# Two attentions of a hybrid layer run as one sequence of steps, with PSUM banks set aside

## The diff under test

The differential and the memory steps are written in one loop, the memory's lagging by 4 steps (layer 0) or 2 (layer 1). Score banks come from pools that are claimed ahead (four for the differential scores, one for the memory scores, then two for the first groups of the recurrence's linear), which leaves three in the common turn. The groups 0 and 1 of `L_hg` are issued inside the loop. The norm of the differential output comes behind the loop. The memory units start as soon as the queries of their head are there. On ScalarE the copies of the linears come one step later (`lag`), and one cast comes after the copies of the turned keys. The probabilities and statistics of the memory attention have storage of their own.

```diff
--- before.py
+++ after.py
@@ -2231,14 +2231,13 @@
                 self.nk = sum(x.shape[1] for x in keys(0)) // 128
 
             def stats(self, i):
-                return st[:, (i % 4) * 8:(i % 4) * 8 + 8]
+                return stm[:, (i % 4) * 8:(i % 4) * 8 + 8]
 
         def scores_pe(pe, A, i):
             for j, kap in enumerate(A.keys(i)):
-                b = bank.take("s", A.name, i, j)
+                b = bank.take_in("s", "s", A.name, i, j)
                 pe.wait_ge(*bank.free("s", A.name, i, j))
-                for done in A.ready:
-                    pe.wait_ge(*done)
+                pe.wait_ge(*A.ready(i))
                 pe.matmul(PS[b][:, 0:kap.shape[1]], A.q(i), kap, True, True).then_inc(*att.pe.up("scores", A.name, i, j))
 
         def exp_v(dve, A, i):
@@ -2353,7 +2352,8 @@
         mq = [buf(10752, 3, 512)[:, j, :] for j in range(3)] + [buf(26624, 512)]
         mk = buf(24576, 4, 256)
         mv = buf(25600, 2, 512)
-        PM, PTM = buf(0, 2, 256), buf(512, 2, 256)
+        PM, PTM = (T[:, x, :].rearrange("p (a b) -> p a b", a=2) for x in range(2))
+        stm = sm[:, 0:32]
 
         def tok_pe(pe, l, ready):
             for g in L_tok[l].groups:
@@ -2374,11 +2374,11 @@
                     act.wait_ge(*split.pe.at("used", g.last))
                     act.copy((qt, kt_, vt)[g.key][:, t, :], ps(L_tok[l].name, g.key, t)[:, :]).then_inc(
                         *bank.emptied((L_tok[l].name, g.key, t), da.a, "tok", l, g.key, t))
-            cast_to(act, g.last + 3)
             for h in range(4):
                 act.wait_ge(*da.pe.at("turn", l, h, 1))
                 act.copy(kT2[:, h, :], ps("qk", l, h, 1)[:, :]).then_inc(
                     *bank.emptied(("qk", l, h, 1), da.a, "turned", l, h))
+            cast_to(act, g.last + 3)
             act.wait_ge(*da.v.at("lam sums", l))
             act.activation(sm[:, 76:78], sm[:, 76:78], ACT.Exp).then_inc(*da.a.up("lam", l))
 
@@ -2418,7 +2418,7 @@
             h, c = i // 4, (i % 4) * 128
             if stage == 0:
                 for d in range(2):
-                    b = bank.take("ds", l, i, d)
+                    b = bank.take_in("ds", "ds", l, i, d)
                     pe.wait_ge(*bank.free("ds", l, i, d))
                     pe.wait_ge(*da.a.at("turned", l, 3))
                     pe.wait_ge(*da.v.at("turned", l, 3))
@@ -2530,6 +2530,9 @@
             for g in L_mq[l].groups:
                 linear_pe(pe, L_mq[l], lambda g: [(hx, S, ready)], groups=[g])
                 yield
+            for g in L_hg[l].groups[0:2]:
+                unit_pe(pe, L_hg[l], g, g.units[0], [(hx, S, ready)], [bank.take_in("first", L_hg[l].name, g.key, 0)])
+                yield
 
         def mem_a(act, l):
             if l == 0:
@@ -2540,16 +2543,28 @@
                 act.wait_ge(*split.pe.at("used", g.last))
                 act.copy(mq[g.key - 12], ps(L_mq[l].name, g.key, 0)[:, :]).then_inc(
                     *bank.emptied((L_mq[l].name, g.key, 0), mem.a, "mq", l, g.key))
+                if g is L_mq[l].groups[-1]:
+                    cast_to(act, g.last + 3)
                 yield
 
-        def diff(run, beside, stages=(4, 3, 2, 1, 0)):
-
-
-            for t in range(20):
+        def attentions(l, own, memory, beside, stages, later, lag=False, end=lambda: None):
+
+
+            slots, late = ((0, 2, 6, 10, 14, 17, 20), 4) if l == 0 else ((0, 4, 8, 12, 17, 19), 2)
+            for t in range(late + 19):
+                if t - 1 in slots and lag and t > 1:
+                    next(beside, None)
                 for stage in stages:
                     if 0 <= t - stage < 16:
-                        run(stage, t - stage)
-                if t % 4 == 0:
+                        own(stage, t - stage)
+                if t == 1 and lag:
+                    next(beside, None)
+                if t == 16:
+                    end()
+                for stage in later:
+                    if 0 <= t - late - stage < 16:
+                        memory(stage, t - late - stage)
+                if t in slots and not lag:
                     next(beside, None)
             last_of(beside)
 
@@ -2559,16 +2574,7 @@
             return Attention(f"m{l}", lambda i: mq[i // 4][:, (i % 4) * 128:(i % 4) * 128 + 128],
                              lambda i: [mk[:, i // 4, :]], lambda i, j: mv[:, j, (i // 4) * 128:(i // 4) * 128 + 128],
                              128 ** -0.5, lambda i: MIXX[:, i % 4, (i // 4) * 128:(i // 4) * 128 + 128], 128, PM, PTM,
-                             [mem.a.at("mq", l, 15)])
-
-        def memory(run, beside, stages=(3, 2, 1, 0)):
-
-            for t in range(19):
-                for stage in stages:
-                    if 0 <= t - stage < 16:
-                        run(stage, t - stage)
-                next(beside, None)
-            last_of(beside)
+                             lambda i: mem.a.at("mq", l, 12 + i // 4))
 
         def da_norm_v(dve, l):
 
@@ -2697,7 +2703,7 @@
                 hg.v.mark("totals", l, n)
 
         def recur_in_pe(pe, l, ready):
-            linear_pe(pe, L_hg[l], lambda g: [(hx, S, ready)])
+            linear_pe(pe, L_hg[l], lambda g: [(hx, S, ready)], groups=L_hg[l].groups[2:])
 
         def recur_in_a(act, l):
             bounds_a(act, l)
@@ -3103,9 +3109,15 @@
             for l in range(2):
                 ready = parts_done(ins_of[l].name, [ins_of[l]], 0, True)
                 tok_pe(pe, l, ready)
-                diff(lambda stage, i: da_pe(pe, l, stage, i), mem_pe(pe, l, ready))
                 A = mem_attention(l)
-                memory(lambda stage, i: (scores_pe, Nothing(), turn_pe, values_pe)[stage](pe, A, i), iter(()))
+                bank.claim("ds", 4)
+                bank.claim("s", 1)
+                attentions(l, lambda stage, i: da_pe(pe, l, stage, i),
+                           lambda stage, i: (scores_pe, Nothing(), turn_pe, values_pe)[stage](pe, A, i),
+                           mem_pe(pe, l, ready), (4, 3, 0), (3, 2, 0), False,
+                           lambda: [bank.release("ds"), bank.claim("first", 2)])
+                bank.release("s")
+                bank.release("first")
                 recur_in_pe(pe, l, ready)
                 hv = hv_pe(pe, l, ready)
                 recurrence(lambda at: [next(hv) for _ in range(HV_TILES[at])], lambda h: equal_pe(pe, l, h), lambda lev, h: level_pe(pe, l, lev, h),
@@ -3160,10 +3172,10 @@
             ln_v(dve, ln_in)
             for l in range(2):
                 tok_v(dve, l)
-                diff(lambda stage, i: da_v(dve, l, stage, i), iter(()), (1, 2))
                 A = mem_attention(l)
-                memory(lambda stage, i: (Nothing(), exp_v, turn_v, values_v)[stage](dve, A, i), da_norm_v(dve, l),
-                       (1, 3))
+                attentions(l, lambda stage, i: da_v(dve, l, stage, i),
+                           lambda stage, i: (Nothing(), exp_v, turn_v, values_v)[stage](dve, A, i), iter(()), (1, 2), (1, 3))
+                last_of(da_norm_v(dve, l))
                 recur_in_v(dve, l)
                 none_ = Nothing()
                 recurrence(lambda at: hv_v(dve, l, at), lambda h: keys_v(dve, l, 0, h), lambda lev, h: level_v(dve, l, lev, h), lambda h: gain_v(dve, l, h), none_,
@@ -3221,10 +3233,10 @@
             ln_a(act, ln_in, lambda: mem_keys_a(act, 0))
             for l in range(2):
                 tok_a(act, l)
-                diff(lambda stage, i: da_a(act, l, stage, i), mem_a(act, l))
                 A = mem_attention(l)
-                memory(lambda stage, i: (Nothing(), exp_a, turn_a, Nothing())[stage](act, A, i), iter(()))
-                cast_to(act, L_mq[l].groups[-1].last + 3)
+                attentions(l, lambda stage, i: da_a(act, l, stage, i),
+                           lambda stage, i: (Nothing(), exp_a, turn_a, Nothing())[stage](act, A, i), mem_a(act, l),
+                           (4, 3, 1), (2, 1), True)
                 recur_in_a(act, l)
                 recurrence(lambda at: hv_a(act, l, at), lambda h: equal_a(act, l, h), lambda lev, h: level_a(act, l, lev, h),
                            lambda h: far_a(act, l, h), lambda h: recur_out_a(act, l, h),
```

## What the kernel has to compute

```python
# hybrid_layer, per layer; 4 heads each
proj = x @ w_in
...
s = einsum('bqhcd,bkhcd->bhcqk', qi, k); p = softmax(s)          # differential: 512 keys, two halves of 64
a = p[:, :, 0] - lam * p[:, :, 1]
da_o = rms_norm(einsum('bhqk,bkhv->bqhv', a, v), da_norm_g) * (1.0 - lam_init)
...
# recurrence: gates of hg_q, hg_ff, hg_fb (12 groups of 128 columns of w_in), then a chunked scan
...
s = einsum('bqhd,bmhd->bhqm', q * 128 ** -0.5, mk)                # memory: 256 keys
mx_o = einsum('bhqm,bmhd->bqhd', softmax(s), mv)
mix = concatenate([da_o, hg_o, mx_o], -1) @ w_out
```

## Where the time went without the edit

| | before |
|---|---|
| median of three runs | 3365.29 us (3361.67 to 3366.26) |
| the profiled execution | 3366.22 us, span 3364.4 us |
| TensorE busy / VectorE / ScalarE / GpSimd | 96% / 42% / 39% / 42% |
| first differential score, layers 0 and 1 | 1806.85, 2628.2 us |
| first matmul of the recurrence's linear, layers 0 and 1 | 1920.72, 2729.67 us |
| values of the memory (layer 0 only), TensorE | 14.00 us |
| roots in the norm, first to last instruction | 1897.88 to 1900.13 us |
| cast of the fourth group's weights, layer 0 | 1928.31 us, 1.04 us long |

### Profiler output for the unedited kernel

The page is one execution under the profiler, slowest core; times in us unless marked ns, Lnnn a source line. Parts: engine busy times, 40 slices in busy tenths (PEclk is TensorE's granted clock), DMA queues, the critical chain, the costliest instruction groups (busy, mean ns, idle before and its releaser), DMA issues.

```text
span 3364.4 us, 40474 instructions
## 1 busy us (share of the span) xinstructions
PE 3241.5 (96%) x16396; PEld 2581.4 (77%) x16396; DVE 1424.0 (42%) x2554; ACT 1304.0 (39%) x2312; POOL 1399.6 (42%) x788
## 2 busy tenths in 40 slices
PE   7999999999998999999999999999999989999998
PEld 4865888888874556788886688888887668878886
DVE  5657231222237773321224677242322659334142
ACT  4222331322245665432333534343333543444243
POOL 2224422222253445444462145644455226554446
PEclk9999999999999999999999999999999999999999
DMA  6144233121122001323232020423233111122321
GB/s 251 55 166 182 76 107 113 51 69 64 51 91 74 13 13 51 133 81 113 81 120 76 31 73 6 155 85 97 97 91 113 51 51 49 52 88 83 112 81 57
DMA packets 85638, 286.09 MB, mean 85 GB/s; under 512 B 9771, under 2 KB 10347, under 8 KB 84940
## 3 DMA queue, kind: packets, MB, share of 16 engines
q1 hardware_dynamic: 85452, 283.50, 25.5%
HBM read 281.37 MB, written 2.10 MB: 84 GB/s over the span
## 4 chain that ended last, share of the span: by engine, by line
PE 85%; DVE 10%; ACT 2%; issue 1%; DMA 1%; POOL 1%; SPq 0%; DVEq 0%; ACTq 0%
PE ps L477 21%; PE ps L480 21%; PE ps L478 21%; PE ps L2021 2%; PE ps L517 2%; PE ps L518 2%; PE ps L519 2%; DVE T L2822 1%; PE ps L2091 1%; PE ps L455 1%; PE ps L2425 1%; PE ps L2439 1%; PE ps L456 1%; PE ps L457 1%; PE ps L2923 1%
## 5 line engine op out<-in xcount | busy, mean ns | idle before, releaser
L429 POOL TENSOR_TENSOR WL<-ring,WH 128x1024 fp32r<-128x1024 f32 (+2 forms) x443 | 960.8, 2172 | 1516.0 <-ACT WH L420 1515.6
L477 PE MATMUL ps<-HX,WH 128*128 128x512 f32 x1768 | 695.4, 393 | 2.6 <-POOL WL L429 2.6
L480 PE MATMUL ps<-HX,WL 128*128 128x512 f32 x1768 | 692.1, 391 | 0.0
L478 PE MATMUL ps<-HX,WH 128*128 128x512 f32 x1768 | 690.5, 391 | 0.0
L420 ACT CAST WH<-ring 128x1024 fp32r<-128x1024 f32 (+2 forms) x443 | 420.2, 950 | 371.0 <-PE ps L480 312.9
L477 PE MATMUL ps<-FR,WH 128*128 128x512 f32 x1120 | 419.0, 374 | 0.3 <-DVE FR L3017 0.3
L478 PE MATMUL ps<-FR,WH 128*128 128x512 f32 x1120 | 409.6, 373 | 0.0
L477 PEld LDWEIGHTS ps<-HX,WH 128*128 128x128 f32 x1768 | 332.4, 188 | 82.2 <-issue 7.4
L480 PE MATMUL ps<-FR,WL 128*128 128x512 f32 x1120 | 389.3, 373 | 0.0
L480 PEld LDWEIGHTS ps<-HX,WL 128*128 128x128 f32 x1768 | 333.7, 189 | 50.0
L478 PEld LDWEIGHTS ps<-HX,WH 128*128 128x128 f32 x1768 | 332.8, 188 | 48.9
(11 more groups left out here) (391 smaller groups left out, 5094.2 us busy)
## 6 DMA issues: line engine op xcount, KB each, us to landing
ring<-in_w_mod SPq DMA_DIRECT2D x96, 512.0 KB, 6.4
ring<-in_ffn_w_up SPq DMA_DIRECT2D x88, 512.0 KB, 3.4
ring<-in_w_up SPq DMA_DIRECT2D x88, 512.0 KB, 3.4
ring<-in_w_in_tok SPq DMA_DIRECT2D x40, 512.0 KB, 3.6
ring<-in_w_in_feat SPq DMA_DIRECT2D x32, 512.0 KB, 3.4
ring<-in_ffn_w_down SPq DMA_DIRECT2D x32, 384.0 KB, 3.1
ring<-in_w_out SPq DMA_DIRECT2D x32, 384.0 KB, 3.1
ring<-in_w_down SPq DMA_DIRECT2D x32, 384.0 KB, 3.1
```

What stands on the lines that cost most here:

```text
L429: pool.tensor_tensor(WL[:, p % SPLITS, 0:n], ring.ap(r), WH[:, p % SPLITS, 0:n], ALU.subtract).then_inc(*ring.frees(r, split.g, "low", p))
L477: pe.matmul(o, high, xh, first, False)
L478: pe.matmul(o, high, xl, False, False)
L480: m = pe.matmul(PS[bs[i]][:, 0:N], low, get(k)[0], False, last)
```

## Measured

The kernel now needs 1.1% more time.

| | before | changed |
|---|---|---|
| median of four runs | 3365.72 us | 3401.80 us (3397.77 to 3404.78) |
| the profiled execution | 3366.22 us, span 3364.4 | 3397.77 us, span 3395.9 |
| ratio, 95% interval | | 1.0112 [1.0099, 1.0124] |
| first score to the third group of the recurrence's linear, layers 0 and 1 | 124.9, 112.4 us | 125.6, 115.6 us |
| third group to fourth group | 5.4, 5.4 us | 20.9, 20.9 us |

The account below looks back on a forecast made before the run. TensorE was taken to bound the stretch; each layer loses 6 to 7 us because the fourth group starts later. 3365 + 13, less about 1 for earlier first exponentials, gives 3377 us, range 3366 to 3388.

Parts of the forecast that it names:

- TensorE bounds the stretch: Both attentions and the linear's two moved groups: TensorE's own work sets the time, 110 and 96 us in the two layers.
- The merged sequence ends after 116 and 104 us: Overlapped attentions, layers 0 and 1: TensorE's own 110 and 96 us plus 6 and 7.5 us.
- the supplement: Merged sequence: 6 and 7.5 us added to TensorE's work for start, last latencies and coupling through three free banks.
- The fourth group of the recurrence's linear starts 20.7 us after the attention's last matmul: Behind the merged sequence: one group, 5.4 us, is all TensorE has meanwhile, so it idles about 15 us.
- The terms as listed: Chain before the fourth group: norm 12 us, bounds 3, table load 1.3, one activation, cast 1.05, low part 2.4.
- Each layer loses 6 to 7 us to the fourth group: Fourth group's start after the first score: 136.7 and 124.7 us instead of 130.2 and 117.8; TensorE's later work absorbs nothing.
- The strongest way to the other side: Merged sequence packs without the added 6 and 7.5 us, chain behind it 2 us shorter: about 3360 us; no separate chance.

## Review

### Why the direction was right and the size wrong

The change made the kernel 36 us slower, 3365.7 to 3401.8 us; 3377 us was predicted, with a range up to 3388. The cause has two parts, and each was taken away alone. The larger: the memory attention has one PSUM bank for its scores, so TensorE waits for ScalarE 15 times a layer, 31 us in all, in the sequence into which the two attentions were merged: with a second bank the kernel took 3363.5 us, 38 less than the changed kernel. The other: the norm of the differential output now runs behind the sequence, with ScalarE's casts of the next weights behind the norm: with four casts put ahead of it the kernel took 3373.9 us, 28 less, and with the norm left out 3374.2 us. With the second bank and the casts ahead together it took 3334.9 us, 30 us below the kernel before: the overlap does gain, and the two losses ate more than it gained.

- **TensorE bounds the stretch, and overlapping the attentions removes its idle time.** Right. The prediction gave TensorE's own work as 110 and 96 us for the two layers. With two score banks the merged sequence takes 108.0 and 95.3 us, of which TensorE is idle 0.9 and 1.9. Before, the same work took 124.9 and 112.4, with 10.6 and 11.4 idle. The rest of the gain is busy time, part of it clock: before, the granted clock was 0.97 over either stretch, and with two score banks 1.00.
- **The merged sequence ends after 116 and 104 us, with 6 and 7.5 us for start, last latencies and coupling through three free banks. This is the step that failed.** It took 125.6 and 115.6 us, so the supplement was 15.6 and 19.6 us and not 6 and 7.5. It was also put on the wrong banks. Three common banks are not what costs: with only two left, and two for the memory scores, the sequence was 17.6 and 20.3 us shorter. What costs is the single score bank: TensorE's next memory score must wait for the memory exponential, and that stands in ScalarE's order behind a copy, two differential exponentials of 0.69 us each and another copy. A step is 4.88 us with one bank and 3.82 with two. The loop could be added up ahead of the run, once the order of ScalarE's steps was written down beside TensorE's. The trace of before gives, as an estimate, some 2.2 us for score, values and transposes on TensorE and some 2.8 us for ScalarE's two copies and three exponentials, 5.0 together. The prediction added up TensorE's work alone. The two misses, 9.6 and 11.6 us, 1.6 us of the second being a slow clock, are 21 of the 25 us that the prediction was off. The Trainium skill, "Perfetto Trace Analysis", section "Optimizing Tensor Performance", says that independent matmul groups should rotate through different PSUM banks so that the emptying of one overlaps the matmuls of the next; the trace agrees, 4.88 against 3.82 us. By the Trainium skill, "PSUM — Partial Sum Buffer", section "PSUM bank collisions raise a hardware error", engines have to be kept apart by bank and quadrant and not by address, so two halves of one bank would be no way out; no run here shows that.
- **The fourth group of the recurrence's linear starts 20.7 us after the attention's last matmul, and TensorE idles about 15.** Right: 20.9 us and 15.2, in both layers. (The terms as listed, with 0.6 us for the activation, add up to 20.4.) Leaving the norm out brings the idle time down to 2.9 us, so 12.3 of it are the norm's.
- **Each layer loses 6 to 7 us to the fourth group, and nothing behind absorbs it.** The size follows from the failed step: the fourth group came 16.2 and 18.6 us later relative to the first score. That nothing behind absorbs it is nearly right: from the fourth group of layer 0 to the first score of layer 1 TensorE took 691.1 us before and 690.9 after, and from the fourth group of layer 1 to the end 618.3 and 615.0, with a granted clock of 0.98 and 0.99. The spans of these two executions lie 31.5 us apart, the medians 36.
- **Not in the sum at all:** TensorE's granted clock after its idle 15 us. It was 0.54 and 0.61 from 1940 to 1950 and from 1950 to 1960 us, and the fourth group's first weights started 1.45, 1.28, 1.28 and 0.87 us apart instead of 0.68 in layer 0, about 2.2 us, and about 1.5 in layer 1. The granted clock from 1954 to 1957 us was 0.50, the lower of the two levels, 1.2 against 2.4 GHz. The Trainium skill, "TensorE: Matmul & The Clock Gate", Part 1, says that the clock gate follows how busy the engine has recently been; the rows agree. The net of the two executions does not show these microseconds: the 690.9 us that begin with this slow stretch are no longer than the 691.1 of before.
- **The strongest way to the other side, 3360 us, by a sequence that packs tightly and a shorter chain behind it.** With two score banks the sequence packed even more tightly than assumed, and the kernel stood at 3363.5 us, equal to before within the measurement: the idle 15.2 us a layer gave back nearly all of the 17 us that the overlap had gained.

What stays open: whether the memory exponential placed ahead of the differential ones on ScalarE would free the single bank early enough; it was not tried. Of the 25 us by which the prediction was off, some 4 are in neither sequence; where they arose is open, as the two profiled executions lie closer together than the medians.

### What to carry to other kernels

When two pipelines are merged into one sequence, count the busy time of each engine and then close the loops: for each buffer with one copy, follow the write, the place of its reader in the reader's own order, and the next write; here one bank made a step of 3.82 us one of 4.88. Work that filled the gaps of a slow stretch does not vanish when the stretch gets tight; look where it lands and what stands behind it in every engine's order. Casts and loads for later work that wait for nothing but their buffers belong ahead of a wait for another engine's long chain: one line here was worth 28 us.

### What the runs showed of the hardware that was not expected

A wait of 2.9 us of TensorE cost more than itself in both layers, but not at the same place. In the kernel without the norm, weights of the linear started 1.45 and 1.28 us after each other directly behind the wait in layer 0, against 0.68 at the full clock:

```profile
1940.10 0.80 PE L477 MATMUL ps<-HX,WH 128*128 128x512 f32 x1 [2.89 <-POOL WL L429]
1941.55 0.63 PE L477 MATMUL ps<-HX,WH 128*128 128x512 f32 x1
1942.83 0.63 PE L477 MATMUL ps<-HX,WH 128*128 128x512 f32 x1
1943.78 0.40 PE L477 MATMUL ps<-HX,WH 128*128 128x512 f32 x1
```

In layer 1, behind a wait of the same length, TensorE first ran on at full pace and became slow only 1.5 us later, when it was busy again:

```profile
2754.23 0.50 PE L477 MATMUL ps<-HX,WH 128*128 128x512 f32 x1 [2.90 <-POOL WL L429]
2755.04 0.40 PE L477 MATMUL ps<-HX,WH 128*128 128x512 f32 x1
2755.74 0.61 PE L477 MATMUL ps<-HX,WH 128*128 128x512 f32 x1
2757.00 0.63 PE L477 MATMUL ps<-HX,WH 128*128 128x512 f32 x1
```

The granted clock was 0.52 from 1940.1 to 1943.5 us and 0.59 from 2755 to 2759, and against 0.68 us each the starts lost 1.6 and 1.8 us. A wait of 1.75 us in layer 1 of the kernel with four casts ahead was followed by starts 0.81 and 0.69 us apart, at a granted clock of 1.00. So slow matmuls can stand a little behind the wait that goes with them, and a wait of this size is not always followed by them.
